# Retention over the prompt: the decays put in at eviction, the result formed turned over

## What was changed

The decays move from VectorE into the evictions and the state. Token i of a chunk gets its factor when the block rqk is evicted: q is multiplied by 1/tail of its row, k by tail times 1/8, for each head (eight ScalarE instructions of 64 columns in place of one of 512; r_scale is made once per layer from the constant `decays`). The scores need then only the mask `seen`, the keys need no `r_keys`, and the state enters as SF, which is SR times full. Rope works on rows, so that a factor per row commutes with it.

The result is formed turned over: out[half] in B[0] has a head's 64 columns as rows and the 128 tokens as columns. The values are stationary and WR moves, and onto the same place in PSUM the product with SF stationary and q moving is added. q times the state leaves `r_scores`. ScalarE copies the turned result to SBUF and makes SF (`r_copy`), TensorE turns it back with two transposes into T[1] (`r_back`, inside the next block of gates or of the output projection), and ScalarE copies it to HH (`r_head`). `r_result` keeps the update of the state alone.

```diff
@@ attention_pe, prompt_pe @@
+            def r_back(n):
+                pe.wait_ge(E["r_moved"], keep(pe, 3 * n - 2))
+                for i in range(PAIRS):
+                    mm = TR(T[1][:, i * P:(i + 1) * P], r_turned[:, i * P:(i + 1) * P], ident)
+                mm.then_inc(E["r_back_psum"], 1)
...
-            def m_turn():
+            def m_turn(n):
+                wait(pe, E["r_moved"], keep(pe, 3 * n))
...
                     for h in (2 * i, 2 * i + 1):
-                        MM(odd_bank(h)[:, i * P:(i + 1) * P], qkR[half(h), 2 + i, :], qkR[half(h), i, :],
-                           start=True, stop=True)
-                    for h in (2 * i, 2 * i + 1):
-                        mm = MM(odd_bank(h)[:, 256 + HD * i:320 + HD * i], qkR[half(h), i, :],
-                                SR[half(h), i, :], start=True, stop=True)
+                        mm = MM(odd_bank(h)[:, i * P:(i + 1) * P], qkR[half(h), 2 + i, :], qkR[half(h), i, :],
+                                start=True, stop=True)
                 mm.then_inc(E["rS_psum"], 1)
 
             def r_out(n):
                 pe.wait_ge(E["wR_ready"], n + 1)
-                pe.wait_ge(E["kt_ready"], n + 1)
                 pe.wait_ge(E["m_out_read"], n + 1)
+                wait(pe, E["o_read"], n)
+                wait(pe, E["r_moved"], keep(pe, 3 * n))
+                for i in range(PAIRS):
+                    out = B[0][:, i * P:(i + 1) * P]
+                    for h in (2 * i, 2 * i + 1):
+                        MM(out[half(h)], PB[:, RV + h * HD:RV + (h + 1) * HD], WR[:, slot(h), :], start=True, stop=False)
+                    for h in (2 * i, 2 * i + 1):
+                        MM(out[half(h)], SF[half(h), i, :], qkR[half(h), i, :], start=False, stop=True)
                 for h in range(R_HEADS):
-                    MM(B[3][:, h * HD:(h + 1) * HD], WR[:, slot(h), :], PB[:, RV + h * HD:RV + (h + 1) * HD],
-                       start=True, stop=True)
-                for h in range(R_HEADS):
-                    mm = MM(B[3][half(h), 256 + HD * (h // 2):320 + HD * (h // 2)], kt[:, h * HD:(h + 1) * HD],
+                    mm = MM(B[3][half(h), 256 + HD * (h // 2):320 + HD * (h // 2)], PB[:, RK + h * HD:RK + (h + 1) * HD],
                             PB[:, RV + h * HD:RV + (h + 1) * HD], start=True, stop=True)
...
-                project_block(n, "gates", odd)
+                def result_back(k):
+                    if k == 4:
+                        r_back(n)
+                project_block(n, "gates", odd, result_back)
@@ output_pe @@
                             pe.wait_ge(wo_lo_ready, KT * layer + k + 1)
+                            if k == 2:
+                                r_back(NE)
@@ ScalarE @@
+            def r_copy(n):
+                act.wait_ge(E["r_out_psum"], n)
+                cp(r_turned[:], B[0][:, 0:2 * P]).then_inc(E["r_moved"], 1)
+                act.wait_ge(E["r_out_read"], n)
+                for p in range(PAIRS):
+                    op = af(SF[:, p], SR[:, p], ACT.Copy, scale=const("full")[:, p:p + 1])
+                op.then_inc(E["r_moved"], 1)
+            def r_head(n):
+                act.wait_ge(E["r_back_psum"], n)
+                cp(HH[:, 256:512], T[1][:, 0:256]).then_inc(E["r_moved"], 1)
...
+                elif b == "rqk":
+                    for g in range(8):
+                        op = af(PB[:, RQ + HD * g:RQ + HD * g + HD], src[:, HD * g:HD * g + HD], ACT.Copy,
+                                scale=r_scale[:, g:g + 1])
+                    op.then_inc(E["proj_evac"], 1)
...
+                r_copy(n)
                 gate_exp(n)
+                r_head(n)
@@ VectorE @@
             def r_result(n):
                 dve.wait_ge(E["r_out_psum"], n)
-                st(V.tensor_tensor(by_parity(heads(HR)), parity_banks(256, HD), by_parity(bc(const("inter"), HD)),
-                                   ALU.mult))
-                V.tensor_tensor(HR, HR, B[3][:, 0:256], ALU.add)
                 for p in range(PAIRS):
...
             def head_moments(n, sq=sq):
-                dve.wait_ge(E["r_out_read"], n)
+                dve.wait_ge(E["r_moved"], keep(dve, 3 * n))
...
-            def r_keys(n):
-                dve.wait_ge(E["rope_ready"], n + 1)
-                V.tensor_tensor(heads(kt), heads(PB[:, RK:RV]), bc(const("tail"), HD), ALU.mult
-                                ).then_inc(E["kt_ready"], 1)
```

More of the change, by code:

```diff
@@ L81, in layout @@
     return out, at
-C128, N128 = layout([("ident", 128), ("mask", 128), ("dmat", 512), ("inter", 4), ("tail", 4), ("full", 2),
+C128, N128 = layout([("ident", 128), ("decays", 8), ("mask", 128), ("seen", 128), ("full", 2),
                      ("mask_s", 64), ("dmat_s", 256), ("inter_s", 4), ("tail_s", 4), ("full_s", 2),
-                     ("own", 8), ("own4", 4), ("one", 1), ("slot3", 256), ("past", 128), ("past_t", 32)])
+                     ("own", 8), ("own4", 4), ("slot3", 256), ("past", 128), ("past_t", 32)])
 C4, N4 = layout([("parity", 128), ("pair", 2), ("slot", 4), ("ones", 128), ("keep", 64), ("drop", 64),
@@ L127, in shape_constants @@
     put("ident", np.eye(P))
-    put("one", np.ones(P))
     sel = np.zeros((P, 4, P), np.uint16)
@@ L560, in block_scale @@
             V.tensor_scalar(out_scale[:, i:i + 1], wm[:, 1:2], 2.0 ** -14 / U_SCALE, None, ALU.mult)
+            if SAMPLE_ORDER[j] == "rqk":
+                dve.wait_ge(ident_loaded, 32)
+                V.tensor_scalar(r_scale[:], const("decays"), wm[:, 1:2], 2.0 ** -14 / U_SCALE, ALU.mult, ALU.mult)
             if SAMPLE_ORDER[j] == "aq":
@@ L996, in start_pe @@
             pe.wait_ge(table_loaded, 32)
-            nc.tensor.matmul(B[0][0:A_HEADS, 0:TOEP], tab, oneh, start=True, stop=True).then_inc(toep_psum, 1)
+            nc.tensor.matmul(B[0][0:A_HEADS, 0:TOEP], tab, oneh, start=True, stop=True).then_inc(toep_made, 1)
         def prompt_transpose(pe, n):
@@ L1052, in turn_back @@
                 mm.then_inc(E["o_psum"], 1)
-            return scores, values, turn_back
+            def r_back(n):
[3 more added lines that the diff above has]
+                mm.then_inc(E["r_back_psum"], 1)
+            return scores, values, turn_back, r_back
         def prompt_pe(pe, layer):
@@ L1058, in prompt_pe, with project_block @@
             N0 = layer * CHUNKS
-            scores, values, turn_back = attention_pe(pe)
-            def project_block(n, b, odd):
+            scores, values, turn_back, r_back = attention_pe(pe)
+            def project_block(n, b, odd, between=None):
                 i = IDX[b]
@@ L1067, in project_block @@
                     pe.wait_ge(E["q_lo"], keep(pe, n))
-                pair_products(J[i % 2][:, 0:w], lambda k, s: uT[:, s, k, :], pair[b]).then_inc(E["proj_done"], 1)
+                pair_products(J[i % 2][:, 0:w], lambda k, s: uT[:, s, k, :], pair[b], between).then_inc(E["proj_done"], 1)
             def first_block(p, bank):
@@ L1460, in prompt_act @@
             N0 = layer * CHUNKS
-            gate_log, gate_first, gate_exp, values_back, head_rstd, probs, mix_hi = attention_act(act)
+            gate_log, gate_first, gate_exp, values_back, head_rstd, probs, mix_hi, r_copy, r_head = attention_act(act)
             def evac_from(n, b, src, done):
@@ L1715, in output_act @@
             NE, L1, last_layer = (layer + 1) * CHUNKS, layer + 1, layer == DEPTH - 1
-            gate_log, gate_first, gate_exp, values_back, head_rstd, probs, mix_hi = attention_act(act)
+            gate_log, gate_first, gate_exp, values_back, head_rstd, probs, mix_hi, r_copy, r_head = attention_act(act)
             def last_attention():
+                r_copy(NE)
                 gate_exp(NE)
+                r_head(NE)
                 mix_hi(NE - 1)
@@ L2130, in r_weights @@
                 dve.wait_ge(E["rS_psum"], n + 1)
-                V.tensor_tensor(slots(WR), slot_banks(P), slots(heads(const("dmat"))), ALU.mult
+                V.tensor_tensor(WR.rearrange("p (o i) c -> p o i c", o=2), parity_banks(0, P),
+                                const("seen").unsqueeze(1).unsqueeze(1).to_broadcast([P, 2, 2, P]), ALU.mult
                                 ).then_inc(E["wR_ready"], 1)
@@ L2274, in unit @@
                 gate_cap(n, "r")
-                r_keys(n)
                 if more:
```

45 lines of the change are left out of this document (25 added, 20 removed).

## The program it belongs to

```python
k = k * HEAD_DIM ** -0.5
d_mat = jnp.where(diff >= 0, jnp.exp(log_g[:, None, None] * jnp.maximum(diff, 0.0)), 0.0)
inter = jnp.exp(log_g[:, None] * (idx + 1.0))
tail = jnp.exp(log_g[:, None] * (L - 1.0 - idx))
full = jnp.exp(log_g * L)
def step(S, xs):
    qc, kc, vc = xs
    scores = jnp.einsum('bhtd,bhsd->bhts', qc, kc) * d_mat
    o = (jnp.einsum('bhts,bhse->bhte', scores, vc)
         + inter[..., None] * jnp.einsum('bhtd,bhde->bhte', qc, S))
    S_new = full[:, None, None] * S + jnp.einsum('hs,bhsd,bhse->bhde', tail, kc, vc)
    return S_new, o
```

## Baseline

| | us |
|---|---|
| timed runs: median (lowest to highest of 3) | 2019.87 (2018.62 to 2022.43) |
| span of the profiled execution, first to last instruction | 2008.0 |
| TensorE busy | 1956.3 (97%) |
| VectorE busy | 1665.4 (83%) |
| ScalarE busy | 902.0 (45%) |
| GpSimd busy | 305.9 (15%) |

### One profiled run, no edit

One profiled execution on the slowest core, in us unless ns is written; L12 is line 12 of the kernel. 1 busy time (PEld: TensorE's weight loads), 2 busy tenths in 40 slices (PEclk: granted clock), 3 DMA queues, 4 the chain that ended last, 5 costly groups with the idle time before them and its releaser, 6 DMA issues.

```text
span 2008.0 us, 37423 instructions
## 1 busy us (share of the span) xinstructions
PE 1956.3 (97%) x13370; PEld 1102.6 (55%) x13370; DVE 1665.4 (83%) x4130; ACT 902.0 (45%) x2370; POOL 305.9 (15%) x288
## 2 busy tenths in 40 slices
PE   6999999999999999999999999999999999999998
PEld 3555555555555555444455555555555555554453
DVE  7888888888888889664478888888888888888756
ACT  7844454444444446231266444444454445452100
POOL 3011111111111111120011111112111111111100
PEclk9999999999999999999999999999999999999989
DMA  9222222222222224995532222222222222558552
GB/s 336 56 41 62 51 50 50 51 66 53 50 50 50 55 58 134 204 264 142 184 135 61 63 60 50 50 50 50 62 55 55 54 50 50 125 131 191 144 134 94
DMA packets 303429, 184.14 MB, mean 92 GB/s; under 512 B 267847, under 2 KB 277000, under 8 KB 303180
## 3 DMA queue, kind: packets, MB, share of 16 engines
q1 hardware_dynamic: 287348, 151.36, 31.0%
q0 software_dynamic: 7424, 29.43, 4.2%
q10 hardware_dynamic: 8568, 2.18, 0.5%
HBM read 85.24 MB, written 41.06 MB: 63 GB/s over the span
## 4 chain that ended last, share of the span: by engine, by line
PE 84%; DVE 10%; ACT 2%; issue 2%; DMA 1%; DVEq 0%; ACTq 0%
PE J L594 52%; PE J L1352 14%; PE W L1024 2%; PE W L1120 2%; PE W L1150 1%; DMA ST<-ST 1%; PE W L1138 1%; PE W L1109 1%; PE J L1084 1%; ACT W L578 1%; PE T L1129 1%; DVE W L585 1%; PE W L1039 1%; PE W L1051 1%; PE W L1044 1%
## 5 line engine op out<-in xcount | busy, mean ns | idle before, releaser
L594 PE MATMUL J<-W,uT_mix 128*128 128x512 f16 (+2 forms) x3072 | 607.9, 355 | 5.6 <-DVE W L585 4.8
L594 PE MATMUL J<-W,x_mix 128*128 128x512 f16 (+2 forms) x3072 | 603.9, 353 | 3.6 <-issue 2.3
L594 PEld LDWEIGHTS J<-W,uT_mix 128*128 128x128 f16 x3072 | 296.0, 99 | 275.8 <-issue 10.3
L594 PEld LDWEIGHTS J<-W,x_mix 128*128 128x128 f16 x3072 | 295.3, 98 | 270.7 <-issue 6.4
L1471 ACT ACTIVATE PB<-J,out_scale 128x512 f32<-128x512 f32 (+2 forms) x224 | 133.2, 595 | 301.3 <-PE J L594 292.3
L1352 PE MATMUL J<-W,EM_qkR_mix 128*128 128x512 f16 x480 | 115.3, 379 | 0.0
L2468 POOL TENSOR_TENSOR ST<-HH,ge 128x512 f32<-128x512 f32 x32 | 41.4, 1294 | 426.5 <-DVE HH L1911 426.5
L2477 POOL TENSOR_TENSOR ST<-ST,ge 128x512 f32<-128x512 f32 x32 | 67.8, 2120 | 230.8 <-DVE ST L1958 230.8
L1352 PE MATMUL J<-W,x_mix 128*128 128x512 f16 x400 | 99.2, 387 | 0.0
L1435 ACT ACTIVATE sc_xr<-sc_xr,small 128x128 f32<-128x128 f32 x256 | 98.5, 386 | 0.0
L1352 PE MATMUL J<-W,uT_mix 128*128 128x512 f16 x400 | 96.9, 381 | 0.0
(11 more groups left out here) (486 smaller groups left out, 3621.0 us busy)
## 6 DMA issues: line engine op xcount, KB each, us to landing
W<-in_w_in POOLq DMA_DIRECT2D x8, 2048.0 KB, 11.4
mix_d<-ST SPq DMA_DIRECT2D x32, 512.0 KB, 2.6
sc_xr<-in_x_prompt SPq DMA_DIRECT2D x20, 512.0 KB, 4.1
sc_xr<-x SPq DMA_DIRECT2D x20, 512.0 KB, 3.8
ST<-in_w_in POOLq DMA_DIRECT2D x4, 2048.0 KB, 12.7
W<-in_w_out SPq DMA_DIRECT2D x4, 2048.0 KB, 9.1
PB<-in_x_prompt SPq DMA_DIRECT2D x6, 512.0 KB, 4.1
x<-PB SPq DMA_DIRECT2D x6, 512.0 KB, 4.0
```

Source lines behind the costliest of these rows:

```text
L594: mm = nc.tensor.matmul(out, stationary(k, a), moving[:, k, b, :], start=(k == 0 and n == 0), stop=(k == KT - 1 and n == 2))
```

## Measured

Run time went up by 0.52%.

The changed kernel takes 2024.55 us (median of 20 runs, 2022.11 to 2030.32), the kernel before 2014.45 in 20 runs (the three known before the prediction among them): the ratio is 1.0052, 95% interval [1.0042, 1.0062], so 0.5% slower. The profiled execution of after has a span of 2021.6 against 2008.0, +13.6; it took 2023.42, only 1.8 more than its span.

The account below looks back on a forecast made before the run. TensorE's own list was taken to set the 46.65 us unit. Loop +11.2, layer 0's start +1.3 and layer ends +1.4 gave +13.9: 2033.8 us, 0.7% slower; own range 2024 to 2046, overall 2020 to 2047.

Parts of the forecast that it names:

- Rival 3: In the loop, VectorE sets the pace and TensorE's fullness hides slack: up to -47 us, 1973; chance 0.04.
- the group: In r_out, one of four two-head steps of values or state, with its shape change: 0.34 to 0.40 us each.
- Rival 2: In r_out, changes between partial array shapes are free: r_out +0.04, time 2019.4, not slower; chance 0.10.
- the 0.05 of a wait inside a block: In r_back, the transposes interrupt a block of short matmuls: between nothing and 0.12 us, taken as 0.05.
- Rival 4: In the loop, the transposes wait because r_copy is late: 2060 with one microsecond of stall a unit; chance 0.05.
- Rival 1: In r_out, a group's two state matmuls do not run side by side: +12.3 us, 2046; chance 0.15.
- the +1.3: At layer 0's start, eviction of rqk in eight pieces lengthens ScalarE's chain by 1.2, the new scale by about 0.1.
- nothing, give or take 0.5: In each layer's first unit, shorter r_scores (-0.37) and head_moments waiting for the copy (+0.4) cancel.
- VectorE has the chain: -1.4: At each layer's end, VectorE saves 0.5 in head_moments and 0.87 for L2075, so r_out starts 1.4 sooner.
- The branch without that gain: At each layer's end, if VectorE's gain does not arrive: +2.1 us a layer.
- The stall of 1.3 at the third block: In each layer's first output tile, TensorE stands still 1.3 us because the transposes wait for r_copy on ScalarE.
- the timed runs lie 11.87 above the span: For the whole kernel, timed runs were assumed to keep 11.87 us above the profiled span, as before the change.

Follow-up runs that it names:

- e2: Changed kernel with only the decays moved, nothing turned over and TensorE's list as in the kernel before; 2013.90 us, 1.0012 of the kernel before.
- e1: Changed kernel with the second pair of r_out reordered, three groups of one array shape instead of five; 2018.31 us, 1.0034 of the kernel before.
- e6: Kernel before with r_out's products reordered, giving two more changes of array shape; 2018.94 us, 1.0041 of the kernel before.
- e3: Changed kernel without the two transposes that turn the result back; 2018.10 us, 1.0040 of the kernel before.
- e5: Changed kernel with each pair's scaled state in one 128x128 block, its product a whole-array step; 2014.10 us, 1.0008 of the kernel before.
- e12: Changed kernel with rqk evicted by one ScalarE instruction, decays of queries and keys left out; 2023.20 us, 1.0067 of the kernel before.
- e13: Changed kernel with the two pieces that scale the state moved behind the eviction of gates; 2026.10 us, 1.0080 of the kernel before.
- e10: Changed kernel with the mLSTM exponentials and the gate's function ahead of the w_out sums in a layer's last unit; 2025.97 us, 1.0062 of the kernel before.
- e9: e5 with the state scaled behind the eviction of gates and e10's order in the last unit; 2008.04 us, 0.9987 of the kernel before.
- e8: Changed kernel with only the mLSTM exponentials moved ahead of the w_out sums in a layer's last unit; 2024.57 us, 1.0049 of the kernel before.
- e7: Changed kernel with nothing turned over, whole-array state product accumulated ahead of the weights, state scaled late; 2011.66 us, 0.9998 of the kernel before.

## Afterwards

### Why the prediction was off where it was

- **What bounds the kernel** was read rightly: TensorE's list sets the unit, and VectorE's saving goes into its idle time (0.84 to 1.09; e2's period is 46.66). Rival 3 fell.
- **`r_scores`**: predicted -0.37, measured -0.39.
- **`r_out`**: predicted +0.52, measured +0.62. The mechanism (five shapes, 0.12 to 0.15 a change) is shown by e1 and e6; the term that was mis-sized is the group, taken as 0.34, at the low end, and measured as 0.365: the change is 0.145 to 0.15, the upper end of what the earlier trace rows showed. Rival 2 fell with that.
- **`r_back`**: predicted 0.27, measured 0.22 (e3). For the 0.05 of a wait inside a block the rows leave nothing. Rival 4 fell: no idle stands there.
- **Rival 1** fell: the pair with SF (L1168, 0.36) is no longer than the pair of values (0.37), though its two row tiles write one bank; the starts of its two matmuls, which were to be 0.1 or more apart, are 0.006 apart in the trace (288.107 and 288.113). The Trainium skill (TensorEngine Tiling (Array Packing), Restrictions and Gotchas, Gotcha 1) says that different row tiles cannot reach the same PSUM bank at the same time; this trace differs, with the two in different halves of the bank's partitions, and here the measurement decides. The swap that the Trainium skill (TensorEngine Tiling (Array Packing), Performance Considerations) recommends for 64 columns or fewer did make the weights' own product shorter, 0.59 for two pairs in e5 against 0.84, and lost it to the transposes and the changes of shape around it.
- **The start of layer 0**: the +1.3 arrived and did not last. A block of TensorE there begins 1.25 later and ends 0.1 later (56.05 + 6.71 = 62.76, 57.30 + 5.55 = 62.85). TensorE's timelines, of before and then of after, and the windows of both (granted clock 0.76 and 1.00):

```profile
56.05 6.71 PE L594 MATMUL J<-W,uT_mix 128*128 128x512 f16 x24 [3.00 <-DVE W L585]
```

```profile
57.30 5.55 PE L603 MATMUL J<-W,uT_mix 128*128 128x512 f16 x24 [2.68 <-DVE W L594]
```

```profile
56.00:62.00 6.00, 5.95 (x22) 2.42 (x23) 6.00 (x12) 5.91 (x15) 0.00 (x0) 0.76 0.06 13
```

```profile
56.00:62.00 6.00, 4.70 (x21) 1.56 (x21) 5.88 (x13) 5.94 (x15) 0.00 (x0) 1.00 0.00 0
```

  Before, the block ran partly at 1.2 GHz after 3.00 us of idle time; after, it ran at 2.4 GHz after 2.68. The clock gave back what the eviction took; why it stayed up there, the rows don't say.
- **The start of layer 1**: nothing was predicted, and from its first `rows_turn` to the second it became 1.40 shorter, 69.04 for 70.44. `r_scores` has 0.39 of that in the chain of waits. Nearly all the rest is one instruction of VectorE (timelines of all engines, of before and then of after):

```profile
1029.58 1.26 POOL L2512 TENSOR_TENSOR PB<-sc_xr 128x512 f32<-128x512 f32 x1
1029.62 1.36 DVE L2018 SCALAR_TENSOR_TENSOR rows<-EM_qkR_mix 4x128 f32<-4x128 f32 x1
```

```profile
1036.30 0.28 DVE L2061 SCALAR_TENSOR_TENSOR rows<-EM_qkR_mix 4x128 f32<-4x128 f32 x1
```

  Before, it begins 0.04 behind an instruction of GpSimd and ends just behind it. After, the eviction in pieces lets GpSimd's rope begin 1.06 later, and VectorE's instruction begins between two of GpSimd's. In e12, with the eviction whole, it is 1.38 again and the start 70.00. So the dearer eviction gained about 1.0 here, by luck, through where the two lists happen to meet.
- **The first units**: "nothing, give or take 0.5" was predicted. From `rows_turn` to `rows_turn` they grew by 0.76 and 0.85: the unit's own 0.45, and the rest because TensorE waits 0.64 for VectorE where it waited 0.35 and 0.23. The step that failed is the list of ScalarE: I counted the copy back and left out that the two pieces of SF stand ahead of the gate's exponential and wait for VectorE (e13, where that wait is gone).
- **The layer's end**: "VectorE has the chain: -1.4" failed. The step looked for the next bound only behind the transposes and not on ScalarE, though the same text had just lengthened ScalarE's list by 1.2 there. The branch without that gain, +2.1 a layer, is nearer in cause and too high: measured +1.0 and +0.6, of which `r_weights` is 0.0 and -0.6, and the way from there to the output projection +1.0 and +1.1 (the longer `r_out`, run in part at half clock in both layers).
- **The stall of 1.3 at the third block** did not appear as idle time in after. ScalarE's copy ended at 813.43 and the transposes began at 813.75, later than expected, but TensorE was partly at half clock in between (granted 0.59 from 811 to 814) and came there without idle time (timeline of TensorE):

```profile
809.08 0.44 PE L1166 MATMUL W<-WR_nu_kt_xr,PB 128*64 128x128 f32 x4 [1.84 <-DVE WR_nu_kt_xr L2169]
...
812.31 0.63 PE L1376 MATMUL J<-vaug_kw_wo,uT_mix 128*128 128x512 f16 x1
...
813.75 0.38 PE L1066 MATMUL T<-k,r_turned 128*128 128x128 f32 x2
```

  The step itself was right: in layer 0 of e13, with the same list, TensorE waits 1.18 for the copy, in layer 1 of e10 and e12 as well, and in e5 and e9 1.48 in both layers. TensorE's timeline of e13:

```profile
813.27 0.41 PE L1066 MATMUL T<-k,r_turned 128*128 128x128 f32 x2 [1.18 <-ACT r_turned L1466]
```

- **The sum and the time**: the span was predicted as 2021.9 and came as 2021.6, but by luck, from terms that cancel: the loop 11.9 for 11.2, the starts with the first units -0.1 for 1.3, the ends 1.6 for 1.4, and 0.2 from the output projections. The time was 9 us too high for another reason: "the timed runs lie 11.87 above the span". That took three runs against one profiled execution. The profiled execution of after lies 1.8 above its span, and with 20 runs the median of before is 2014.45. The distance of the first three runs was mostly the spread of the runs, not a cost around the span.
- **Left open**: the medians are 10.1 apart, the two profiled spans 13.6. Both profiled runs have a mean clock of 0.990. The loop's 11.9 is in the traces. Of the 20 runs of before the first five are 2018.6 to 2022.4, and the other fifteen have a median of 2012.4. Beside the experiments its medians are 2010.3 to 2011.7, and e8, e10 and e12, whose unit is that of the changed kernel, lie 12.9 to 14.3 above them. So the short 10.1 comes from the runs of before; why its first five were slow does not follow from the records.

### What to carry to other kernels

On a full TensorE, count a list of small products by its changes of array shape as well as by its columns: products of one shape belong side by side, and turning an operand over pays only where it saves more than the changes and transposes that it adds (here 0.25 in the weights' product against 0.22 for the transposes alone). When a step leaves one engine's chain, look for the next bound on every engine that the same change lengthened. Take the distance between span and time from the profiled execution itself, and read small differences from a period that repeats, not from a median that the clock moves.

### What the runs showed of the hardware

- A change of array shape costs TensorE 0.145 to 0.15 us, between the whole array and its halves (e6) as between two partial shapes (e1).
- Two row tiles that write different halves of the partitions of one bank run side by side: 0.36 a group with its change, their starts 0.006 apart (after).
- A float32 matmul over 128 columns is two rows of 0.11, on the whole array (e5, e7) as on a part of it (after); a float32 transpose is one.
- Executions of one kernel with 0.987 and with 0.991 of mean granted clock are 6 to 8 us apart: 2028.9 and 2022.9 on average in the changed kernel, 2014.6 and 2006.8 in the kernel before, run beside the experiments.
- An instruction of VectorE over 4x128 took 1.36 where it began with one of GpSimd of 1.26 and ended with it, and 0.28 where it began between two of GpSimd's (before and after, start of layer 1).
